# Output projection of a hybrid layer as three one-pass products of rounded parts and remainders

**Trace summary.** One profiled execution on the slowest core, in us unless ns is written; L12 is line 12 of the kernel. 1 busy time (PEld: TensorE's weight loads), 2 busy tenths in 40 slices (PEclk: granted clock), 3 DMA queues, 4 the chain that ended last, 5 costly groups with the idle time before them and its releaser, 6 DMA issues.

```text
span 1138.6 us, 21434 instructions
## 1 busy us (share of the span) xinstructions
PE 1020.3 (90%) x9067; PEld 653.1 (57%) x9067; DVE 517.0 (45%) x1023; ACT 294.8 (26%) x666; POOL 209.3 (18%) x172
## 2 busy tenths in 40 slices
PE   4799999999898888888999799998889989889895
PEld 1699999997455677776655444333333333333342
DVE  2776776215874366775200543333322223333344
ACT  2432333536543344443000511110110011111112
POOL 0554555562002232320000200000000000000000
PEclk9899999999888999998999798999999999999998
DMA  9742432426070700103030899999999999999993
GB/s 363 235 149 75 148 132 91 148 75 259 1 301 3 261 3 5 41 3 131 1 148 9 342 347 368 406 427 427 430 425 430 426 429 427 429 425 422 423 420 155
DMA packets 51711, 277.18 MB, mean 243 GB/s; under 512 B 6456, under 2 KB 14008, under 8 KB 35376
## 3 DMA queue, kind: packets, MB, share of 16 engines
q1 hardware_dynamic: 48096, 268.16, 58.6%
q0 software_dynamic: 3536, 7.85, 1.8%
HBM read 276.16 MB, written 4.72 MB: 247 GB/s over the span
## 4 chain that ended last, share of the span: by engine, by line
PE 60%; DMA 25%; DVE 10%; ACT 2%; issue 2%; SPq 1%; DVEq 0%; ACTq 0%
DMA ring_b<-in_w_up 19%; PE ps L766 18%; PE ps L1241 12%; PE ps L1066 7%; DMA kv<-in_w_down 4%; PE ps L1261 4%; DMA ring_b<-in_w_ada 2%; PE ps L705 2%; DVE temp L1900 1%; PE ps L989 1%; PE ps L1042 1%; PE ps L872 1%; PE ps L1015 1%; PE ps L752 1%; PE ps L997 1%
## 5 line engine op out<-in xcount | busy, mean ns | idle before, releaser
L766 PE MATMUL ps<-h_hi,w_split 128*128 128x386 f32 x768 | 199.0, 340 | 0.0
L1241 PE MATMUL ps<-ring_b,temp 128*64 128x512 f32 x512 | 120.4, 624 | 28.7 <-DMA ring_b<-in_w_up 28.7
L766 PEld LDWEIGHTS ps<-h_hi,w_split 128*128 128x128 f32 x768 | 139.8, 189 | 2.8 <-issue 2.7
L620 POOL TENSOR_TENSOR w_split<-ring_a,w_split 128x1024 fp32r<-128x1024 f32 x46 | 114.5, 2490 | 87.7 <-ACT w_split L1380 87.7
L766 PE MATMUL ps<-h_lo,w_split 128*128 128x386 f32 x384 | 130.3, 339 | 0.0
L1241 PE MATMUL ps<-ring_a,temp 128*64 128x512 f32 x512 | 115.4, 603 | 7.5 <-DMA ring_a<-in_w_gate 6.6
L1261 PE MATMUL ps<-mix,temp 128*64 128x512 f32 x256 | 113.1, 595 | 4.2 <-DMA kv<-in_w_down 2.8
L2129 DVE SCALAR_TENSOR_TENSOR temp<-temp,silu_c,ps 128x512 f32<-128x512 f32 x16 | 12.0, 747 | 224.6 <-PE ps L1241 224.6
L1261 PE MATMUL ps<-kv,temp 128*64 128x512 f32 x256 | 113.3, 596 | 0.0
L1241 PEld LDWEIGHTS ps<-ring_b,temp 128*64 128x64 f32 x512 | 37.3, 143 | 110.1 <-issue 69.5
L1725 DVE SCALAR_TENSOR_TENSOR temp<-ps,pc,temp 128x386 f32<-128x386 f32 x136 | 84.3, 620 | 4.8
(11 more groups left out here) (330 smaller groups left out, 1645.1 us busy)
## 6 DMA issues: line engine op xcount, KB each, us to landing
ring_b<-in_w_up SPq DMA_DIRECT2D x24, 2048.0 KB, 18.0
ring_a<-in_w_gate SPq DMA_DIRECT2D x22, 2048.0 KB, 17.2
mix<-in_w_down SPq DMA_DIRECT2D x15, 2048.0 KB, 14.9
kv<-in_w_down SPq DMA_DIRECT2D x15, 2048.0 KB, 20.3
ring_a<-in_w_in SPq DMA_DIRECT2D x11, 2048.0 KB, 7.8
ring_a<-in_w_ada SPq DMA_DIRECT2D x6, 2048.0 KB, 9.2
ring_a<-in_w_gate SPq DMA_DIRECT2D x12, 1024.0 KB, 19.3
ring_b<-in_w_up SPq DMA_DIRECT2D x12, 1024.0 KB, 20.7
```

What stands on the lines that cost most here:

```text
L620: nc.gpsimd.tensor_tensor(w_split[:, n % 4, 1, :, :], slots[slot_of[load]][:, :, c:c + P], w_split[:, n % 4, 0, :, :].bitcast(fp32), ALU.s ...
L766: last = nc.tensor.matmul(ps[:, 2 + n % 3, OUT0:OUT0 + ROW], w[:, k, :], h[:, k, :], start=(k == 0 and x == 0), stop=(k == KD - 1 and x == 2))
L1241: last = nc.tensor.matmul(ps[64 * e:64 * e + 64, 2 + n, :], xg_t[:, k, 64 * e:64 * e + 64], slots[2 * n + e][:, k, :], start=(k == 0), sto ...
```

**Starting point.**

| | before |
|---|---|
| time, median of three runs | 1140.0 us |
| the profiled execution's own span | 1138.6 us |
| PE busy | 1020.3 us (90%) |
| DVE / ACT / POOL busy | 517.0 / 294.8 / 209.3 us |
| products of the output projection (L1066) | 7% of the chain that ended last |
| products of the input projection (L766) | 18% of that chain |
| transfers `ring_b<-in_w_up` | 19% of that chain |
| moved by DMA | 277.18 MB |

**Task.**

```python
proj = h @ lp['w_in']                       # input projection, then two scans
...
y_ssd = rmsnorm(y, lp['ssd_norm_w'])        # SSD scan:         (tokens, 1024)
...
y_dn = o.reshape(bsz, seqlen, DN_WIDTH)     # gated delta scan: (tokens, 1024)
out = jnp.concatenate([y_ssd, y_dn], axis=-1) @ lp['w_out']   # w_out: (2048, 1024), float32
...
x = x + gt1 * m                             # m is that out
h = rmsnorm(x, lp['norm2_w']) * (1 + sc2) + sh2
x = x + gt2 * hier_moe(h, lp)               # 32 experts, w_gate, w_up, w_down of 2 MB each
```

**Modification.** Every weight and every input of the output projection is split into a part rounded to fp32r and the remainder, and a block is made of three products for each of its 16 slices: rounded by rounded, remainder by rounded, rounded by remainder. The work is cut into 16 units (block, half), and `out_products(u)` makes one. ScalarE rounds, GpSimd takes the remainders of the weights and of y, VectorE those of o; a weight's remainder overwrites the weight in its ring slot. The rounded weights of units 0 to 3 lie where ring slot 2 lies, so `w_out`'s transfer into slot 2 waits for unit 3. The rounded weights of the others go round four places in `temp`. The transfer of expert 0's gate weights into slot 0 waits for unit 3 too, that into slot 1 for unit 7, the others for the last unit. The extra expert pass that runs if an expert has more than 64 tokens counts its arrivals on other semaphores.

```diff
+        with nc.sbuf_tensor("ring_a_lo", [P, 2, KD, CHUNK_COLS], fp32r) as ring_a_lo:
+            pass
         ring_a = sb("ring_a", [P, 2, KD, CHUNK_COLS])
 
 
 
         with nc.sbuf_tensor("w_split", [P, 4, 2, KD, P], fp32r) as w_split:
+            pass
+        with nc.sbuf_tensor("ring_b_lo", [P, 2, KD, CHUNK_COLS], fp32r) as ring_b_lo:
             pass
         ring_b = sb("ring_b", [P, 2, KD, CHUNK_COLS])
...
+        with nc.sbuf_tensor("w_out_hi", [P, 4, KD, P], fp32r) as w_out_hi:
             pass
         temp = sb("temp", [P, 8704])
 
...
+        OUT_UNITS = [(b, kh) for kh in range(2) for b in range(4)] + [(b, kh) for b in range(4, KD) for kh in range(2)]
+
+        OUT_HIGH = ["w0", "w1", "w2", "w3", "y0", "y1", "y2", "y3", "o0", "o1", "w4", "w5", "o2"] + [f"w{u}" for u in range(6, 16)]
+        OUT_LOW = [part for part in OUT_HIGH if part[0] != "o"]
+        high_at = {part: n + 1 for n, part in enumerate(OUT_HIGH)}
+        low_at = {part: n + 1 for n, part in enumerate(OUT_LOW)}
+
+        def w_out_parts(u):
+
+            b, kh = OUT_UNITS[u]
+            raw, lo = ((ring_a, ring_a_lo), (ring_b, ring_b_lo))[b // 4]
+            cols = slice((b % 4) * P, (b % 4 + 1) * P)
+            hi = w_split[:, u // 2, u % 2, :, :] if u < 4 else w_out_hi[:, u % 4, :, :]
+            return raw[:, kh, :, cols], hi, lo[:, kh, :, cols]
 
...
-            for i in range(len(loads) - 1):
+            for i in range(len(loads) - 2):
                 load(i)
...
+            sp.wait_ge(unit_mm, 4)
+            load(len(loads) - 2)
             for s in range(RING + 1):
-                if s in (0, 2):
-                    sp.wait_ge(out_mm, 4 + 2 * s)
+                if s in (0, 1):
+                    sp.wait_ge(unit_mm, 4 + 4 * s)
+                elif s == 2:
+                    sp.wait_ge(unit_mm, len(OUT_UNITS))
                 expert_load(0, s)
...
+            def w_out_low(u, parts=1):
+                raw, hi, lo = w_out_parts(u)
+                pool.wait_ge(out_hi_ready, high_at[f"w{u}"])
+                n = KD // parts
+                for i in range(parts):
+                    last = nc.gpsimd.tensor_tensor(lo[:, n * i:n * i + n, :], raw[:, n * i:n * i + n, :], hi[:, n * i:n * i + n, :].bitcast(fp32), ALU.subtract)
+                last.then_inc(out_lo_ready, 1)
+
             for j in range(NJ):
                 for n in (1, 3, 5, 7, 9):
                     inverse_step(j, n)
+                if 1 <= j <= 4:
+                    w_out_low(j - 1, 2)
...
+            for i in range(4):
+                pool.wait_ge(out_hi_ready, high_at[f"y{i}"])
+                k = slice(2 * i, 2 * i + 2)
+                nc.gpsimd.tensor_tensor(mix_lo[:, k, :], mix[:, k, :], yn_hi[:, k, :].bitcast(fp32), ALU.subtract).then_inc(out_lo_ready, 1)
+            for u in range(4, len(OUT_UNITS)):
+                w_out_low(u)
 
...
-            def out_products(b, ks):
-                for k in ks:
-                    load = LOAD_OUT + 2 * (b // 4) + k // KD
-                    last = nc.tensor.matmul(ps[:, 4 + b % 4, 0:TOK], slots[slot_of[load]][:, k % KD, (b % 4) * P:(b % 4 + 1) * P], mix[:, k, :],
-                                            start=(k == 0), stop=(k == 2 * KD - 1))
-                return last
+            def out_products(u):
+                b, kh = OUT_UNITS[u]
+                _, w_hi, w_lo = w_out_parts(u)
+                pe.wait_ge(out_lo_ready, low_at[f"w{u}"])
+                for k in range(KD):
+                    h_hi, h_lo = (yn_hi, o_hi)[kh][:, k, :], mix_lo[:, kh * KD + k, :]
+                    for x, (w, h) in enumerate(((w_hi, h_hi), (w_lo, h_hi), (w_hi, h_lo))):
+                        last = nc.tensor.matmul(ps[:, 4 + b % 4, 0:TOK], w[:, k, :], h, start=(kh == 0 and k == 0 and x == 0), stop=(kh == 1 and k == KD - 1 and x == 2))
+                last.then_inc(unit_mm, 1)
 
...
-            ready(LOAD_OUT)
-            pe.wait_ge(ynorm_ready, KD)
+            pe.wait_ge(out_lo_ready, low_at["y3"])
             for a in range(2):
                 pe.wait_ge(sr_scaled[a], NJ - 1)
-            for b in range(4):
-                out_products(b, range(KD))
-                if b == 1:
+            for u in range(4):
+                out_products(u)
+                if u == 1:
                     turn_outputs(2)
 
...
             for b in range(KD):
-                if b % 4 == 0:
-                    ready(LOAD_OUT + b // 2)
-                    ready(LOAD_OUT + b // 2 + 1)
                 if b == 0:
-                    pe.wait_ge(o_ready, POST_OUT[-1])
+                    pe.wait_ge(o_lo_ready, TT)
                 if b >= 4:
                     pe.wait_ge(x1_ready, b - 3)
-                out_products(b, range(KD if b < 4 else 0, 2 * KD)).then_inc(out_mm, 1)
+                for kh in range(0 if b >= 4 else 1, 2):
+                    out_products(OUT_UNITS.index((b, kh)))
...
+            def w_out_high(u):
+                b, kh = OUT_UNITS[u]
+                raw, hi, _ = w_out_parts(u)
+                if b % 4 == 0:
+                    load = LOAD_OUT + 2 * (b // 4) + kh
+                    act.wait_ge(slot_in[slot_of[load]], 16 * arrivals(load))
+                if u >= 8:
+                    act.wait_ge(unit_mm, u - 3)
+                nc.scalar.copy(hi, raw).then_inc(out_hi_ready, 1)
+
+            def y_high(i):
+                act.wait_ge(ds_mm[1], NJ - 1)
+                act.wait_ge(ynorm_ready, 2 * i + 2)
+                nc.scalar.copy(yn_hi[:, 2 * i:2 * i + 2, :], mix[:, 2 * i:2 * i + 2, :]).then_inc(out_hi_ready, 1)
+
+            def o_high(i):
+                act.wait_ge(o_ready, POST_OUT[i + 1])
+                nc.scalar.copy(o_part(o_hi, i), o_part(mix[:, KD:2 * KD, :], i)).then_inc(out_hi_ready, 1)
+
             for j in range(NJ - 1):
                 decays(j + 1)
                 if j:
                     scaled_state_reads(j)
+                if j < 4:
+                    w_out_high(j)
                 level(j + 1, 4)
                 scaled_values(j)
                 level(j + 1, 6)
+                if j == NJ - 2:
+                    y_high(0)
                 level(j + 1, 8)
+                if j == NJ - 2:
+                    y_high(1)
                 level(j + 1, 10)
                 if j == 3:
                     square_outputs(0)
+                elif j == NJ - 2:
+                    y_high(2)
                 level(j + 1, 12)
                 if j == 3:
                     output_rs(0)
+                elif j == NJ - 2:
+                    y_high(3)
             scaled_state_reads(NJ - 1)
             square_outputs(1)
             output_rs(1)
             scaled_values(NJ - 1)
+            o_high(0)
             square_outputs(2)
             output_rs(2)
-
-
-            act.wait_ge(o_ready, POST_OUT[-1])
+            o_high(1)
+            w_out_high(4)
+            w_out_high(5)
+            o_high(2)
+            for u in range(6, 8):
+                w_out_high(u)
+
+
             for b in range(KD):
                 act.wait_ge(x1_ready, b + 1)
                 nc.scalar.activation(v_t[:, b, :], x1_t[:, b, :], ACT.Square).then_inc(sq_ready, 1)
+                for u in (8 + b,) if b < 4 else (12 + 2 * (b - 4), 13 + 2 * (b - 4)) if b < 6 else ():
+                    w_out_high(u)
...
+            def o_low(i):
+                dve.wait_ge(out_hi_ready, high_at[f"o{i}"])
+                V.tensor_tensor(o_part(mix_lo[:, KD:2 * KD, :], i), o_part(mix[:, KD:2 * KD, :], i), o_part(o_hi, i).bitcast(fp32), ALU.subtract).then_inc(o_lo_ready, 1)
+
+            o_low(0)
+            o_low(1)
             gated_outputs(2)
+            o_low(2)
...
-                dve.wait_ge(out_mm, b + 1)
+                dve.wait_ge(unit_mm, OUT_UNITS.index((b, 1)) + 1)
```

More of the change, by code:

```diff
@@ L86, in hybrid_step @@
             pass
+        with nc.sbuf_tensor("ring_b_lo", [P, 2, KD, CHUNK_COLS], fp32r) as ring_b_lo:
+            pass
         ring_b = sb("ring_b", [P, 2, KD, CHUNK_COLS])
         with nc.sbuf_tensor("h1_hi", [P, KD, ROW], fp32r) as h1_hi:
+            pass
+        with nc.sbuf_tensor("yn_hi", [P, KD, TOK], fp32r) as yn_hi:
             pass
@@ L94, in hybrid_step @@
         with nc.sbuf_tensor("below_ada_c", [P, KD * CHUNK_COLS], fp32), nc.sbuf_tensor("ada_c", [P, KD, CHUNK_COLS], fp32) as ada_c:
+            pass
+        with nc.sbuf_tensor("mix_lo", [P, 2 * KD, TOK], fp32r) as mix_lo:
             pass
@@ L101, in hybrid_step @@
         q_t = sb("q_t", [P, KD, TOK])
+        with nc.sbuf_tensor("o_hi", [P, KD, TOK], fp32r) as o_hi:
+            pass
         kv = sb("kv", [P, 2 * KD, TOK])
@@ L247, in hybrid_step @@
         states_out = sem("states_out")
-        out_mm = sem("out_mm")
+        out_hi_ready = sem("out_hi_ready")
+        out_lo_ready = sem("out_lo_ready")
+        unit_mm = sem("unit_mm")
+        o_lo_ready = sem("o_lo_ready")
         kvt_mm = sem("kvt_mm")
@@ L391, in hybrid_step @@
```

(15 more changed lines are left out.)

**Effect.** The edit saved 1.1% of the run time.

The changed kernel takes 1127.04 us (median of four runs, 1125.35 to 1132.96), the kernel before 1140.7 us beside it. The ratio is 0.9891 with a 95% interval of 0.9867 to 0.9915: 13.7 us less by the medians, and between 9.7 and 15.2 us less by the interval. The profiled execution spans 1124.9 us, against 1138.6 before.

The account below looks back on a forecast made before the run. The prediction took TensorE alone, with four-pass fp32 products, to bound the output projection. Its terms, -15.8 + 2 (scan) + 1 (late w_out) = -12.8 us, gave 1127 us, with a range of 1122 to 1135.

Parts of the forecast that it names:

- TensorE's term: Output projection: 256 fp32 records taking 82.6 us become 384 one-pass products taking 66.8 us, 15.8 us less on the path.
- Casts and subtractions fit under the units: Output projection: 16 ScalarE casts of 1.05 us and 16 GpSimd subtractions of 2.49 us fit under units of 4.2 us.
- The delta scan: One scan step: y's first rounding waits 1.09 us for state products, then delays a level copy about 0.8 us; +2 us.
- The late half of w_out: Output projection: its late arrival holds ScalarE's in-order queue while expert 0's gate weights share the transfers; +1 us.
- Its transfers start as the projection ends, and so an earlier projection starts that stream earlier: Expert stage: it waits for weights (28.7 us idle ahead of up products), so its weight stream moves with the projection.
- The full shift: From the projection through the expert stage: everything behind moves as a whole, so -12.8 us reaches the kernel's end.

**Why the prediction came out right, and which steps did not.**

The forecast was 1127 us, in a range of 1122 to 1135, and the kernel took 1127.04 us. The main cause of the gain is TensorE's own time in the output projection: three one-pass products of rounded parts and remainders take less than one fp32 product. The projection went from 93.2 to 77.9 us, and with fp32 products put back, all casts, subtractions, units and transfers kept, the kernel took 1141.3 us, 1.001 times the time before (0.9988 to 1.0032).

- **TensorE's term, forecast at -15.8 us: right.** The products' pieces of the chain sum to 82.8 us before (128 fp32 products, 0.647 us each) and 67.6 us after (384 one-pass products, 0.176 us each): -15.2 us, 18%. Of the Trainium skill, "FP8 and Floating Point Precision", TensorE Precision Notes, says that true fp32 makes four passes through the array. Three passes for four would by that save an estimated quarter, 20.7 of 82.8 us; the trace gives 18%, because a one-pass product comes every 0.176 us while a quarter of an fp32 product is 0.162 us. The weight loads, 0.188 us each and in flight for 72 of 77.9 us, are the likely reason; no run shortened them.
- **Casts and subtractions fit under the units: right.** A unit is one half of a block of 128 features, 24 products in 4.24 us, and TensorE waited for none of its inputs in the projection. The margin is thinner than the forecast took it for. With the third product left out, which makes a unit 2.8 us, the kernel took 1110.7 us, 16.3 us less where 22.5 were due. TensorE waited 2.8 us in all for VectorE's remainder of o (the scan's output) and the evictions behind it, and VectorE is an engine that the forecast did not price.
- **The delta scan, forecast at +2 us, measured at +1.4: right in part.** The forecast had the first rounding of y wait for the last state products and then hold up ScalarE's copy of a level, a stage of the scan's matrix inverse, out of PSUM. That happened, but it is only half of the loss. ScalarE's scaling of the last values began 27.6 us behind the step's new values before and 29.9 us after, so 2.3 us were lost. The subtraction of VectorE that leads there started 1.1 us later, and it took 1.93 us instead of 0.68, beside GpSimd's remainder of y: 1.2 us that the forecast had at nothing. With the rounding behind that copy the first product of the projection came 1.9 us sooner, in one profiled run, and the subtraction still took 2.00 us. The net 1.4 us is smaller than the delay because about 1.0 us came back in the transposes and products behind it (1.51 and 3.10 us for 1.97 and 3.61). In the 7.9 us up to the projection's first product the granted clock was 0.78, a mean between its levels of 1.2 and 2.4 GHz, and in the last 6.5 us before the change it was 0.50, the lower level. In the 10 us ahead of these stretches TensorE was busy for 8.5 us, and for 7.5 before the change.
- **The late half of w_out, forecast at +1 us: missed.** ScalarE did wait 2.2 us for these weights, but TensorE had units 4 to 7 to work on, and waited for nothing. The term is 0.
- **"Its transfers start as the projection ends, and so an earlier projection starts that stream earlier": the failed step.** The full shift did reach the end, but this is not what carried it. With the two gate transfers of the first expert pair, 4.2 MB or 10 us of the stream, held back until the projection's last unit, the kernel took 1127.5 us, the same. The stream is not what leads at that point: between the projection's end and 40 us behind the first gate product it has gaps that add up to about 10 us, as it waits for slots that TensorE has yet to empty. Routing and the first pairs lead there (projection's end to first gate product: 28.8 us before and after), and the whole chain moved with the projection's end.

The projection's -15.3 us, the scan's +1.4, nothing for w_out and +0.2 in the expert stage make the measured -13.7 us. The forecast of -12.8 us had two terms that together were 1.6 us too large, and 0.5 us too much gain. That the time itself was met within 0.2 us is luck: these errors offset each other in part, and the kernel before took 1140.7 us beside the changed one and 1140.0 when the forecast was made. In the scan, too, two causes of about a microsecond each and a faster clock stand where the forecast had one.

**What to carry to other kernels.**

Where fp32 products with a moving side of some 384 columns bound a stage on TensorE, three one-pass products of rounded parts and remainders saved 18% of their time here. That holds if the casts and subtractions fit under a unit, with VectorE's share counted, and if they stay out of the way of a recurrence on the same engines. Put a new instruction behind the one on its engine that the critical chain waits for, above all if the new one has a wait of its own. And look at what GpSimd's new work runs beside: a VectorE instruction on the chain can grow with it. Last, do not take a stream's busy share late in a stage as its state at the start: holding 10 us of transfers back is the test, and here it cost nothing.

**What was not expected of the hardware.**

Some of VectorE's instructions become far longer beside GpSimd's subtractions. The scalar_tensor_tensor over 128x16 elements takes 0.17 us in the kernel before, where GpSimd rests, and 2.38 us in the changed kernel, about the length of one subtraction (2.4 us). VectorE's timeline before:

```profile
544.35 0.17 DVE L2008 SCALAR_TENSOR_TENSOR amp<-mod,pc 128x16 f32<-128x16 f32 x1
544.55 0.83 DVE L2012 TENSOR_TENSOR temp<-cums,amp 128x288 f32<-128x288 f32 x2
```

VectorE and then GpSimd in the changed kernel:

```profile
538.43 4.57 DVE L2102 TENSOR_TENSOR mix_lo<-mix,o_hi 128x1024 fp32r<-128x1024 f32 x2
...
546.58 2.38 DVE L2108 SCALAR_TENSOR_TENSOR amp<-mod,pc 128x16 f32<-128x16 f32 x1
549.00 2.99 DVE L2112 TENSOR_TENSOR temp<-cums,amp 128x288 f32<-128x288 f32 x2
```

```profile
539.22 6.04 POOL L696 TENSOR_TENSOR ring_a_lo<-ring_a,w_out_hi 128x1024 fp32r<-128x1024 f32 x2 [19.12 <-ACT w_out_hi L1617]
...
546.42 4.88 POOL L696 TENSOR_TENSOR ring_a_lo<-ring_a,w_out_hi 128x1024 fp32r<-128x1024 f32 x2 [1.16 <-ACT w_out_hi L1617]
...
583.64 4.74 POOL L696 TENSOR_TENSOR ring_b_lo<-ring_b,w_out_hi 128x1024 fp32r<-128x1024 f32 x2 [7.42 <-ACT w_out_hi L1617]
```

The delay goes both ways: two of GpSimd's subtractions take 6.04 us beside VectorE's and 4.74 us alone. Of the Trainium skill, "SBUF — State Buffer", Who interferes with whom, says that a VectorE instruction with two inputs in SBUF contends with a GpSimd instruction that reads SBUF, over a shared pair of ports that is locked exclusively. These traces agree, as 2.38 us for 16 elements a partition fit a wait for one subtraction and not a share of it. In the projection of the changed kernel it costs nothing, since four units of 4.2 us cover it; with units of 2.8 us it reached the path. In the last step of the scan it is on the path: VectorE's subtraction over 128x512 elements takes 1.93 us beside GpSimd's remainder of y, and 0.68 us before.
